# A Hymba block on eight cores: split of the down weights moved in its queue, root table loaded early, four keep-warm products for seven, inversion parts reassigned

## The edit

Five places are touched.

- `x_sums(0)` is issued behind the last slice of unit 1 and no longer behind its fourth.
- INVERT_AT: parts (9, 10), (11, 12), (13, 14) at (1, 1), (2, 0), (2, 1) become 9 at (1, 1), 10 and 11 at (2, 0), 12 at (2, 1), and 13 and 14, with the two transposes, at (3, 0). HIGHEST moves from (3, 0) to (3, 2).
- `keep_warm(7, 4)` in place of `keep_warm(7, 7)`.
- ScalarE's copy of the down weights' high part is a function `down_hi(j)`. For j from 1 to 20 it stands ahead of gelu(j) and its waits; for j = 0 and j = 21 it stands behind gelu(0) and gelu(20). Before, each stood between gelu(j) and the copy hhi(j).
- Behind the last hhi, ScalarE takes the root of a constant into a spare column of `fsum`, which makes it load the table of the root there.

```diff
--- before.py
+++ after.py
@@ -239,7 +239,7 @@
         cc = [[sb(f"cc{n}{m}", [P, OWN], at=at) for m in range(2)] for n in range(2)]
         gated = [bank[4], bank[7]]
         fsq, ft, y = (sb(n, [P, 2, HALF], at=at) for n in ("fsq", "ft", "y"))
-        fsum = sb("fsum", [P, 3], at=at)
+        fsum = sb("fsum", [P, 4], at=at)
         assert at[0] <= hi_at[1]
 
 
@@ -328,6 +328,7 @@
             return slice(HD * n, HD * n + HD)
 
         LAST = TILES - 1
+        LATE = PJ - 1
 
 
 
@@ -341,11 +342,11 @@
         BY_HEAD = [(p, odd) for p in range(NP) for odd in range(2)]
         BY_SOLVER = [(p, odd) for p in (0, 2, 1, 3) for odd in range(2)]
         INVERT_FIRST = (0, 1, 2)
-        INVERT_AT = {(0, 0): (3, 4), (0, 1): (5, 6), (1, 0): (7, 8), (1, 1): (9, 10), (2, 0): (11, 12), (2, 1): (13, 14)}
+        INVERT_AT = {(0, 0): (3, 4), (0, 1): (5, 6), (1, 0): (7, 8), (1, 1): (9,), (2, 0): (10, 11), (2, 1): (12,), (3, 0): (13, 14)}
         BESIDE = {(0, 3): [("VALUES", 0)],
                   (1, 1): [("SCORES", 0)], (1, 2): [("BIAS", 0)], (1, 3): [("SCORES", 1)],
                   (2, 0): [("BIAS", 1)], (2, 1): [("SCORES", 2)], (2, 2): [("BIAS", 2)], (2, 3): [("SCORES", 3)],
-                  (3, 0): [("BIAS", 3), ("HIGHEST", 0)], (3, 3): [("EXP", 0)],
+                  (3, 0): [("BIAS", 3)], (3, 2): [("HIGHEST", 0)], (3, 3): [("EXP", 0)],
                   (4, 0): [("SHARE", 0)], (4, 1): [("EXP", 1)], (4, 2): [("SHARE", 1)], (4, 3): [("PROBS", 0), ("EXP", 2), ("RT", 0)],
                   (5, 0): [("SHARE", 2)], (5, 1): [("PROBS", 1), ("EXP", 3)], (5, 2): [("MR_HALO", 0), ("SHARE", 3)], (5, 3): [("PROBS", 2), ("EXP", 4), ("RK", 0)],
                   (6, 0): [("SHARE", 4)], (6, 1): [("PROBS", 3)], (6, 2): [("PROBS", 4)], (6, 3): [("ATT", 0)]}
@@ -493,7 +494,7 @@
                     e.matmul(bank[u % 4][:], hi[:, k, :], xhi[h][:, k, :], start=k == 0, stop=False)
                     e.matmul(bank[u % 4][:], hi[:, k, :], xlo[h][:, k, :], start=False, stop=False)
                     m = e.matmul(bank[u % 4][:], lo[:, k, :], xhi[h][:, k, :], start=False, stop=k == KT - 1)
-                    if u == 1 and k == 3:
+                    if u == 1 and k == KT - 1:
                         x_sums(0)
                     if k in between:
                         products_G(between[k])
@@ -972,7 +973,7 @@
                 output_projection(m_)
             e.wait_ge(m_squared, 3)
             sums(bank[3], msq, OT, m_summed)
-            keep_warm(7, 7)
+            keep_warm(7, 4)
 
 
             def up(j, m_):
@@ -1305,7 +1306,18 @@
                 e.activation(xn2[:, d, :], hT[:, d, :], ACT.Copy, scale=par[:, G_FFN + d:G_FFN + d + 1]).then_inc(xn2_made, 1)
             e.wait_ge(h_summed, 1)
             e.activation(rstd[:, 1, 0:OT], bank[4][:, 0:OT], ACT.Sqrt, bias=par[:, EPS_:EPS_ + 1], scale=1.0 / D).then_inc(h_root, 1)
+            def down_hi(j):
+                e.wait_ge(d_raw[j % DRAWS], 16 * (j // DRAWS + 1))
+                if j == 0:
+
+                    e.wait_ge(y_gated, 2)
+                if j >= DRAWS:
+                    e.wait_ge(down_used, j - DRAWS + 1)
+                e.activation(dhi[j % DRAWS][:], draw[j % DRAWS][:], ACT.Copy).then_inc(dhi_made, 1)
+
             for j in range(PJ):
+                if 0 < j < LATE:
+                    down_hi(j)
                 e.wait_ge(conv_made, 2 * j + 1)
                 if j >= 2:
                     e.wait_ge(hlo_made, j - 1)
@@ -1314,15 +1326,13 @@
                     for n in range(2):
                         e.wait_ge(h_turned, n + 1)
                         e.activation(htok[:, n, :], bank[5 + n][:], ACT.Copy).then_inc(h_kept, 1)
-                e.wait_ge(d_raw[j % DRAWS], 16 * (j // DRAWS + 1))
                 if j == 0:
-
-                    e.wait_ge(y_gated, 2)
-                if j >= DRAWS:
-                    e.wait_ge(down_used, j - DRAWS + 1)
-                e.activation(dhi[j % DRAWS][:], draw[j % DRAWS][:], ACT.Copy).then_inc(dhi_made, 1)
+                    down_hi(0)
+                if LATE <= j + 1 < PJ:
+                    down_hi(j + 1)
                 e.wait_ge(hid_made, j + 1)
                 e.activation(hhi[j % DRAWS][:], gated[j % 2][:, 0:OWN], ACT.Copy).then_inc(hhi_made, 1)
+            e.activation(fsum[0:8, 3:4], ones[0:8, 0:1], ACT.Sqrt)
             e.wait_ge(down_used, PJ)
             for n in range(2):
                 e.activation(fsq[:, n, :], bank[5 + n][:], ACT.Square, accum_out=fsum[:, n:n + 1]).then_inc(f_squared, 1)
```

## What the kernel has to compute

```python
xn = rms_norm(x, norm_mix_pre)
p = xn @ w_in
mix = concat([sink_window_attention(q, k, v, sinks), rwkv7_time_mix(p[..., ATT_PROJ:], ...)]) @ w_out
h = x + rms_norm(mix, norm_mix_post)
u = causal_conv3(rms_norm(h, norm_ffn_pre) @ ffn_w_up)      # 2 * 2816 channels
gate, val = split(u)
f = (gelu_tanh(gate) * val) @ ffn_w_down
y = h + rms_norm(f, norm_ffn_post)
```

## Where the time went without the edit

| what | value |
|---|---|
| three runs | 443.3, 444.93, 446.5 us; median 444.93 |
| profiled execution, its own time | 444.57 us |
| its span, slowest core (core 3) | 442.8 us |
| spans of cores 0 to 7 | 441.0, 437.8, 437.3, 442.8, 442.2, 441.9, 437.8, 437.2 us |
| granted TensorE clock, cores 0 to 7 | 0.966, 0.969, 0.978, 0.965, 0.957, 0.965, 0.969, 0.972 |
| busy on core 3 | TensorE 385.9, VectorE 309.5, ScalarE 193.9, GpSimd 123.3 us |
| chain that ended last, by engine | TensorE 53%, VectorE 30%, ScalarE 5%, DMA 3% |

### Its profile

The page is one execution under the profiler, slowest core; times in us unless marked ns, Lnnn a source line. Parts: engine busy times, 40 slices in busy tenths (PEclk is TensorE's granted clock), DMA queues, the critical chain, the costliest instruction groups (busy, mean ns, idle before and its releaser), DMA issues.

```text
span 442.8 us, 11610 instructions; the slowest of 8 cores (437.2 to 442.8 us)
## 1 busy us (share of the span) xinstructions
PE 385.9 (87%) x4812; PEld 321.6 (73%) x4812; DVE 309.5 (70%) x791; ACT 193.9 (44%) x364; POOL 123.3 (28%) x92
## 2 busy tenths in 40 slices
PE   0889999799789988888686898999889999999992
PEld 0558677577567667776574777899589999999991
DVE  0875688889759999869589466316566666766773
ACT  2938555767224847435231576320342322322232
POOL 0424447424322000502101111000024544455442
PEclk9999999899999999899687999999999999999998
DMA  7993203122202243013300001039978999888311
GB/s 188 319 311 120 95 30 114 48 65 78 96 6 93 83 156 98 10 67 83 113 3 1 5 4 53 3 116 308 336 288 306 303 329 321 313 310 306 97 48 47
DMA packets 19636, 62.76 MB, mean 142 GB/s; under 512 B 2104, under 2 KB 3264, under 8 KB 19584
## 3 DMA queue, kind: packets, MB, share of 16 engines
q1 hardware_dynamic: 19584, 62.02, 42.4%
HBM read 61.49 MB, written 0.52 MB: 140 GB/s over the span
## 4 chain that ended last, share of the span: by engine, by line
PE 53%; DVE 30%; issue 7%; ACT 5%; DMA 3%; POOLq 1%; POOL 1%; SPq 0%; DVEq 0%; ACTq 0%
PE banks L988 17%; PE banks L999 6%; DVE s_outer L1500 3%; DVE s_Tblk L1504 3%; PE banks L954 3%; PE banks L614 3%; DMA s_xraw<-in_x 3%; PE banks L493 2%; PE banks L494 2%; PE banks L495 2%; DVE s_xraw L1359 2%; PE banks L750 2%; DVE s_xsq L1347 2%; PE banks L730 2%; PE banks L786 1%
## 5 line engine op out<-in xcount | busy, mean ns | idle before, releaser
L1847 POOL TENSOR_TENSOR s_wlo<-s_draw,s_whi 128x1024 fp32r<-128x1024 f32 x15 | 35.4, 2357 | 93.7 <-ACT s_whi L1323 93.7
L1794 POOL TENSOR_TENSOR s_wlo<-s_raw,s_whi 128x1024 fp32r<-128x1024 f32 x18 | 44.7, 2481 | 60.0 <-ACT s_whi L1045 59.9
L493 PE MATMUL banks<-s_xhi,s_whi 128*128 128x512 f32 x136 | 55.7, 409 | 2.8 <-DVE s_xlo L1368 2.2
L988 PEld LDWEIGHTS banks<-s_xn,s_far 128*128 128x128 f32 x448 | 52.3, 190 | 1.6 <-issue 0.5
L494 PE MATMUL banks<-s_xlo,s_whi 128*128 128x512 f32 x136 | 53.1, 391 | 0.0
L495 PE MATMUL banks<-s_xhi,s_wlo 128*128 128x512 f32 x136 | 53.1, 391 | 0.0
L988 PE MATMUL banks<-s_xn,s_far 128*128 128x130 f32 x448 | 52.6, 274 | 0.0
L493 PEld LDWEIGHTS banks<-s_xhi,s_whi 128*128 128x128 f32 x136 | 25.6, 188 | 14.1 <-issue 5.5
L988 PEld LDWEIGHTS banks<-s_xn,s_raw 128*128 128x128 f32 x256 | 29.7, 190 | 0.6
L988 PE MATMUL banks<-s_xn,s_raw 128*128 128x130 f32 x256 | 29.8, 274 | 0.0
L495 PEld LDWEIGHTS banks<-s_xhi,s_wlo 128*128 128x128 f32 x136 | 25.7, 189 | 5.6
(11 more groups left out here) (279 smaller groups left out, 845.1 us busy)
## 6 DMA issues: line engine op xcount, KB each, us to landing
s_raw<-in_units SPq DMA_DIRECT2D x49, 512.0 KB, 6.6
s_far<-in_units SPq DMA_DIRECT2D x32, 512.0 KB, 7.3
s_draw<-in_units SPq DMA_DIRECT2D x22, 512.0 KB, 5.8
s_xraw<-in_x SPq DMA_DIRECT2D x8, 512.0 KB, 12.9
s_table<-in_table SPq DMA_DIRECT2D x1, 768.0 KB, 5.1
s_x_own<-in_x SPq DMA_DIRECT2D x1, 520.0 KB, 3.7
s_gend<-in_gend SPq DMA_DIRECT2D x1, 512.0 KB, 14.1
out<-s_y SPq DMA_DIRECT2D x2, 256.0 KB, 2.1
```

What stands on the lines that cost most here:

```text
L493: e.matmul(bank[u % 4][:], hi[:, k, :], xhi[h][:, k, :], start=k == 0, stop=False)
L988: m = e.matmul(bank[n % 4][:, 0:OT], w[:, k, :], xn2[:, k, :], start=k == 0, stop=k == KT - 1)
L1794: e.tensor_tensor(wlo[u % SPLITS][:], slot(SPLIT[u])[:], whi[u % SPLITS][:].bitcast(F32), ALU.subtract).then_inc(lo_made, 1)
L1847: e.tensor_tensor(dlo[j % DRAWS][:], draw[j % DRAWS][:], dhi[j % DRAWS][:].bitcast(F32), ALU.subtract).then_inc(dlo_made, 1)
```

## Forecast, written ahead of the run

TensorE was taken as the bound from the first down product on, with standstills and low clock in the inverse stage. Terms -0.25 + 0.1 - 1.35 - 1.2 - 0.4 = -3.1 us gave 441.6 us, range 439.0 to 444.6.

## Timing with the edit

The kernel now needs 1.4% less time.

The changed kernel takes **438.63 us**, the median of four runs (436.79 to 440.24), against 445.53 us for the kernel before (443.3 to 446.5, four runs). The ratio is 0.9858, with an interval of 0.9817 to 0.9899. The prediction was 441.6 us, by terms that sum to 3.1 us, and the measured step is 6.9 us, about twice that. The profiled execution took 437.94 us.

A forecast was written before the change was run, and what follows sets the result against it.

The forecast's parts named there:

- The unread products: Ahead of the sums of h: four keep-warm products for seven start those sums 1.35 us sooner; ends 0 and -1.8.
- down_hi: Down products: earlier copies cost nothing for j 1 to 20 and free down(21) from its wait, -1.2 us.
- the table: Kernel end: the root's table loads early, hidden by down(21), so the last root starts sooner, -0.4 us.
- The moved standstill: Inverse stage: TensorE's 4.19 us ahead of ROW_V 4 returns as 4.2 us ahead of W 4, low clock behind.
- the +0.1: Inverse stage: net cost in us of the whole new deal of inversion parts; ends -1.5 and +2.0.
- HIGHEST: Behind the transposes on VectorE: its four additions can be held until GpSimd's copies end, up to +0.6 us on T21 4.
- In tile 1 nothing changes ahead of part 9: Inverse stage, tile 1: the new deal leaves the unexplained 3.45 us standstill as it was; no gain counted.
- x_sums(0): Sums of x: start some 0.5 us later behind twelve products; ScalarE's queue then sets split_hi(4), gain -0.25 us.
- a standstill costs twice: Inverse stage: TensorE's idle time costs once itself, once by slow work behind it, 9.4 and 5.4 us past restart.
- the end of -2.2: Sums of x: favourable end of that term, in us, where the whole lead of unit 2 comes through.
- B: Inverse stage: moved standstill costs less, or the early lead comes through too; 440.0 us, down to 438.5; chance 0.22.
- C: Inverse stage: the slow spell behind W 4 is of the 9.4 us kind, +1.9, so 443.5 us; chance 0.17.

The follow-up runs named there:

- undo_inversion: The changed kernel with the inversion parts and HIGHEST dealt as before: 438.71 and 439.54 us, ratio to the kernel before 0.9859.
- bias_only: The changed kernel with each score bias on VectorE directly behind its scores: 437.55 to 440.74 us over six runs, ratio to the kernel before 0.9891 in five.
- part10_back: The changed kernel with inversion part 10 alone put back from (2, 0) to (1, 1), ahead of BIAS 1: 437.93 us in one run.
- undo_x_sums: The changed kernel with the square sums of x back behind the fourth slice of unit 1: median 441.46 us over nine runs, ratio to the kernel before 0.9929.
- keep_none: The changed kernel with no keep-warm (unread) product at all: 438.76 us in one run.

## Looking back

### Why the prediction was right in sign and half in size

**Tail and end: right.** The unread products came to -1.21 us for -1.35, down_hi to -1.12 for -1.2, the table to -0.40 for -0.4. In its own stretch each is confirmed alone by the kernel that undoes it; in the kernel's time none of the three can be seen. down_hi was costed at no cost between j = 1 and 20, and no gelu waits for a draw.

**The moved standstill: right in place and size, with a longer spell behind it.** 4.2 us was forecast and 4.11 to 4.21 measured, with a low clock behind it. The spell behind the restart was forecast at 5.4 us and is 7.0 to 8.3 us on the eight cores (on core 3 from 239.31 to 247.3). S 5 to S 9 came to 26.48 us on core 3, for 25.85 before. The +0.12 of the mean is that small only because cores 0 and 4 of the kernel before took 27.5 and 26.7 us, so its nearness to the +0.1 is luck. BIAS 2 came 0.25 us later, as forecast: TensorE's wait at ROW_B 3 grew from 1.08 us on core 0 to 1.33.

HIGHEST did not matter: its last two-input addition ended at 240.18, before W 4's products did (240.37), so TensorE's T21 was not held. By the Trainium skill (SBUF — State Buffer, section "SBUF: two separate sides") each of its three two-input additions beside GpSimd's copies, of some 0.4 us each, would be locked out while one copy runs. They took 0.17, 0.14 and 0.32 us. The last of them ended at 240.18 together with GpSimd's second copy, so at most one met the lock, and for the rest of one copy. What failed is the forecast's reading that the additions would be held until all copies end: its +0.6 us did not come.

**"In tile 1 nothing changes ahead of part 9": wrong.** This is the step that failed. Taking part 10 out of tile 1 puts BIAS 1 1.39 us earlier, and ROW_V 3 was waiting for it, 1.54 us. I said that part 10 delays BIAS 2 by 0.25 us, and never asked which bias it stops delaying: counted, the two make -1.14 us, and 11.67 to 10.53 us in S 3 to S 5 is what cores with an undisturbed clock measured. I read only the slowest core, on which a slow clock hid the wait. The term was +0.1 us for the deal and came to -1.2 us (S 2 to S 9) between these two profiled runs, and to -1.5 on the means of the kernels with either deal.

**x_sums(0): the mechanism was right, the term too small.** ScalarE's own queue sets split_hi(4), as forecast. But on cores where the clock held, fold to root gave 1.0 us (27.16 to 26.14) for 0.25. The sums were to start some 0.5 us later than before; they start 0.14 us behind the fold on core 3, as before (26.99 behind 26.84). That they start at 27.35, near the 27.5 forecast, is luck: the fold itself ended 0.37 us later in this run. So the 0.5 us of delay, which was set against the gain, did not come, and the 0.83 us that ScalarE had stood idle ahead of split_hi(4) went whole. From the first root to split_hi(4) it is 7.32 us (29.35 to 36.67) for 8.26 (28.98 to 37.24).

The larger part that I left out is the clock: I wrote that a standstill costs twice, and didn't apply it to the 2.05 us ahead of the sums, since on core 3 the clock held. On four of eight cores it fell and cost 1.4 to 2.8 us more. The mean is -1.5 us; the end of -2.2 that I gave for this term was the nearer one. On core 1 of after the squares were early (fold done at 24.08) and the sums had to queue behind unit 1, which is where the 29.6 is from.

**Not forecast:** S 14 to y_own is 5.9 us on all cores where it was 5.9 or 6.7. The five cores of before with 6.7 are those on which the clock fell behind S 14. From 281 to 284 us the granted clock was 0.50 on core 1, and 1.00 on core 2, which has 5.9. This fall is on 9 of 16 cores with the old inversion deal (before and undo_inversion), and on 3 of 64 of the eight kernels that have part 12 behind BIAS 2 and the biases where they were. So it goes with the deal; why the clock falls there is not shown, as TensorE had not stood still for more than 0.23 us in the 8 us ahead of the fall. In bias_only it is back on four cores. These 0.5 us are thus not pure chance, but nothing in the forecast holds them.

Of the rivals, B came nearest: 440.0 us because "the early lead comes through too". That the standstill costs less, its other half, did not happen. C's condition, a longer spell behind W 4, came about in part, with 7.0 to 8.3 us between the 5.4 and the 9.4, but not its price of 1.9 us: S 5 to S 9 is 26.0 us on the four cores with 7.0 to 7.3 us and 26.5 on the four with 8.0 to 8.3. The Trainium skill (TensorE: Matmul & The Clock Gate, Part 1) has the clock's monitor run free of the kernel, and the runs agree: the same 1.54 us wait in part10_back was followed by a fall on three cores and by none on three.

### What to carry to other kernels

A part taken out of a queue helps whatever stands right behind it there: list the consumers of that, not only of what it is moved ahead of, count both, and read them on several cores, since on the slowest one a low clock can hide the wait. Price each standstill of TensorE with a fall of the clock behind it on some cores, also where the core that is read shows none: here one of 1.54 us had it on three cores of six. Unread products that cover such a gap pay (four, 1.4 us), further ones cost their own time. Compare stretches between landmarks over all cores: on eight cores a gain of 1 us disappears in the maximum, but not in a stretch that has the same length on each.

### What the runs showed of the hardware

- TensorE's unnamed standstill of 1.2 to 4.2 us goes with a burst of 2 MB of loads at a DMA share of about 1. Spread over four states, the same loads left none on eight cores. VectorE worked on through it (2.00 of 2.00 us in 209 to 211).
- A fall of the clock follows idle times of 1.5 to 2 us on some cores and not on others: after 1.99 us on core 0 of undo_x_sums it fell, and after 1.64 to 2.82 us it held on cores 3, 5, 6 and 7. After 3.78 us (keep_none) and after the 4.11 to 4.21 us ahead of W 4 (changed kernel) it was low on all eight cores. It also fell without a standstill (behind S 14, five cores of before).
- With the same instructions S 4 to S 5 of part10_back is 4.9 us on five cores and 7.8 us on three, on which the clock was low.
- The load of the root's table took 1.28 us, and its price on the path was 0.40, as it ran beside VectorE's 1.29 us of products with gend.
